# Four modulation rows summed by TensorE between the levels of the triangular inverses

**Profile.** The page is one execution under the profiler, slowest core; times in us unless marked ns, Lnnn a source line. Parts: engine busy times, 40 slices in busy tenths (PEclk is TensorE's granted clock), DMA queues, the critical chain, the costliest instruction groups (busy, mean ns, idle before and its releaser), DMA issues.

```text
span 957.7 us, 9238 instructions; the slowest of 8 cores (934.9 to 957.7 us)
## 1 busy us (share of the span) xinstructions
PE 729.4 (76%) x3120; PEld 462.3 (48%) x3120; DVE 572.5 (60%) x1130; ACT 263.7 (28%) x551; POOL 441.7 (46%) x503
## 2 busy tenths in 40 slices
PE   0689899999898999899996606675875839475667
PEld 0648544455398999886756602232321304132223
DVE  2735759976549998854339583083653829092734
ACT  5412333335434443135330110120212121120221
POOL 6036556620346565410005277456473756557541
PEclk9979999999959999799999757688795968787689
DMA  8944841130422332223186699999999899989993
GB/s 266 308 85 132 260 135 43 38 96 0 106 69 81 98 89 89 88 89 88 45 246 186 206 318 339 334 312 329 316 312 332 280 330 313 334 281 335 327 336 135
DMA packets 71151, 194.05 MB, mean 203 GB/s; under 512 B 10945, under 2 KB 13249, under 8 KB 70977
## 3 DMA queue, kind: packets, MB, share of 16 engines
q0 software_dynamic: 38016, 138.43, 43.9%
q1 hardware_dynamic: 33090, 55.05, 19.2%
HBM read 192.93 MB, written 0.52 MB: 202 GB/s over the span
## 4 chain that ended last, share of the span: by engine, by line
PE 49%; DVE 13%; issue 12%; DMA 11%; POOL 8%; ACT 4%; another core or an unknown queue 3%; SPq 0%; DVEq 0%; ACTq 0%
PE pair L1846 13%; PE pair L1620 12%; POOL arena L1560 8%; DMA arena<-v_tab,idx 6%; PE pair L1135 4%; PE pair L1156 4%; DMA arena<-w_ada 4%; PE pair L1576 3%; PE pair L1450 1%; DVE rows L605 1%; DVE arena L744 1%; DVE top L743 1%; PE pair L1403 1%; DMA arena<-w_in 1%
## 5 line engine op out<-in xcount | busy, mean ns | idle before, releaser
L1620 PE MATMUL pair<-arena,diag 128*128 128x512 f32 x480 | 254.3, 692 | 147.8 <-issue 118.5
L1620 PEld LDWEIGHTS pair<-arena,diag 128*128 128x128 f32 x480 | 103.2, 221 | 298.2 <-issue 289.9
L1560 POOL DMA_INDIRECT arena<-u_tab,idx x128 | 122.0, 953 | 159.0 <-DVE idx L1686 97.1
L1846 PE MATMUL pair<-arena 128*128 128x512 f32 (+3 forms) x560 | 179.1, 480 | 6.1 <-DMA arena<-w_in 4.8
L1560 POOL DMA_INDIRECT arena<-v_tab,idx x128 | 127.0, 992 | 117.0 <-DVE dots L1698 37.0
L1698 DVE CUSTOM_DVE_ANT_0 arena<-arena 128x1024 f32<-128x1024 f32 x128 | 153.7, 1259 | 6.9 <-issue 3.2
L1073 POOL TENSOR_TENSOR arena<-arena,level 128x512 f32<-128x512 f32 x56 | 79.6, 1442 | 122.7 <-PE pair L1135 56.4
L1650 ACT ACTIVATE diag<-ident,act 128x128 f32<-128x128 f32 x120 | 46.0, 399 | 324.7 <-remote 137.9
L1846 PEld LDWEIGHTS pair<-arena 128*128 128x128 f32 x560 | 91.5, 195 | 86.9 <-issue 79.4
L1702 DVE TENSOR_REDUCE gs<-ce 128x1 f32<-128x16 f32 x8 | 1.4, 170 | 177.3 <-ACT ce L1640 94.4
L622 POOL TENSOR_SCALAR arena<-arena,c_sb 128x128 f32<-128x128 f32 x64 | 45.2, 706 | 49.2 <-DMA arena<-w_ada 43.7
(11 more groups left out here) (271 smaller groups left out, 887.5 us busy)
## 6 DMA issues: line engine op xcount, KB each, us to landing
arena<-w_ada SPq DMA_DIRECT2D x10, 2048.0 KB, 11.3
arena<-w_in SPq DMA_DIRECT2D x6, 2048.0 KB, 10.7
arena<-w_query SPq DMA_DIRECT2D x4, 2048.0 KB, 10.1
arena<-x SPq DMA_DIRECT2D x2, 2048.0 KB, 12.7
arena<-w_ada POOLq DMA_DIRECT2D x8, 512.0 KB, 5.0
arena<-w_out SPq DMA_DIRECT2D x2, 2048.0 KB, 8.5
arena<-u_tab,idx POOLq DMA_INDIRECT x128
arena<-v_tab,idx POOLq DMA_INDIRECT x128
```

Of the source, the lines that this page charges most:

```text
L1560: pool.indirect_dma_start(out=ring[n % RING], out_offset=None, in_=(u_tab if kind == "u" else v_tab)[:, :], in_offset=bass.IndirectOffsetO ...
L1620: ins = pe.matmul(bank(hf), diag[n % 4][:, :], v[:, hf * HALF:(hf + 1) * HALF], start=(n == 0), stop=(n == len(on_pe) - 1))
L1846: ins = pe.matmul(b[:, at:at + wd], stationary(kc), moving(kc), start=(kc == 0), stop=(kc == KC - 1))
```

**Timings so far.**

| what | us |
|---|---|
| measured, median of 3 runs | 962.57 (962.09 to 963.02) |
| profiled execution, span of the slowest core | 957.7 |
| TensorE matmuls busy | 729.4 (76%) |
| VectorE busy | 572.5 (60%) |
| GpSimd busy | 441.7 (46%) |
| ScalarE busy | 263.7 (28%) |

**Computes.**

```python
sh1, sc1, g1, sh2, sc2, g2 = jnp.split(jax.nn.silu(c) @ w_ada[l] + b_ada[l], 6, axis=-1)
h = modulate(rms(x), sh1, sc1)
proj = h @ w_in[l]
...
ya = dsa_attention(...)        # index scores, top 256 of the keys, softmax
yb = gated_deltanet(...)       # chunks: T = inverse of (I + Lmat), then a recurrence
mix = jnp.concatenate([ya, yb], axis=-1) @ w_out[l]
x = x + g1[:, None, :] * mix
h = modulate(rms(x), sh2, sc2)
y = peer(h, w_query[l], sub_keys[l], u_tab[l], v_tab[l])   # top 16 experts of 8 heads
x = x + g2[:, None, :] * y
```

**Patch.** The four rows go through TensorE. VectorE copies c once into a tile `cb` in which each of the 8 parts of c is repeated along 128 columns. For each half row TensorE first multiplies the ones with the row of b (which also spreads the bias), then the 8 tiles of `cb` with the 8 tiles of the weights, all into one bank: 9 matmuls of 512 columns. Of the 8 half rows, two belong to each pair of chunks; two matmuls are issued after each of the two products of a level, in the levels 1 to 5. ScalarE copies the two banks back after its copies of level 5, and the transposes of level 6 into the same banks wait for that. All four rows come over the weights' queue in 8 loads of 2 MB, the next one into a slot when the matmuls of the row in it are done. VectorE's and GpSimd's weighing, GpSimd's loads, and the row sums before the attention and in the residual are gone.

```diff
     add("z", whole(w_in, BZ, HALF))
-    for part in ADA_ROWS[:ROW_G2]:
+    for part in ADA_ROWS:
         add(f"row{part}", ada(part))
...
         for i in range(N_ROWS):
-            released[ROWS0 + i] = (row_sum, i + 1)
+            released[ROWS0 + i] = (row_mm, i + 1)
...
-        def row_weigh_dve(dve, step, n, kc):
-
-            w = weights(dve, ROWS0 + n)
-            if n == kc == 0:
-                dve.wait_ge(bg_in, 16)
-            ins = dve.scalar_tensor_tensor(out=row_half(n), in0=w[:, kc, :], scalar=c_sb[:, kc:kc + 1],
-                                           in1=row_half(n), op0=ALU.mult, op1=ALU.add)
-            if kc < KC - 1:
-                step(ins)
+        def row_spread_dve(dve):
+
+            dve.tensor_copy(cb, c_sb[:, :].unsqueeze(2).broadcast_to([P, KC, P])).then_inc(cb_ready, 1)
+
+        ROW_JOBS = [(n, k) for n in range(N_ROWS) for k in range(KC + 1)]
+        ROW_LEVELS, ROW_STEP = (1, 5), 2
+
+        def row_bank(n):
+            return bank(1 + 2 * (n % 2))
+
+        def row_pe(pe, n, k):
+
+            if k == 0:
+                if n == 0:
+                    pe.wait_ge(bg_in, 16)
+                    pe.wait_ge(cb_ready, 1)
+                if n >= 2:
+                    pe.wait_ge(d_inv, n_large(n // 2 - 1, LEVELS, n % 2))
+                pe.matmul(row_bank(n), ones[:, :], row_half(n), start=True, stop=False)
             else:
-                ins.then_inc(row_sum, 1)
-
-        def gate2_pool(pool, step):
-            pool.wait_ge(bg_in, 16)
-            pool.wait_ge(ada_mm, 4)
-            for n, src in enumerate(gate2_segs):
-                if n:
-                    pool.wait_ge(g2_sum, n)
-                pool.dma_start(g2_slot, src).then_inc(g2_in, 16)
-                acc = rows[:, ROW_G2, n * G2_W:(n + 1) * G2_W]
-                pool.wait_ge(g2_in, 16 * (n + 1))
-                for kc in range(KC):
-                    step(pool.tensor_scalar(g2_slot[:, kc, :], g2_slot[:, kc, :], c_sb[:, kc:kc + 1], None, ALU.mult))
-                    ins = pool.tensor_tensor(acc, acc, g2_slot[:, kc, :], ALU.add)
-                    if kc < KC - 1:
-                        step(ins)
-                    else:
-                        ins.then_inc(g2_sum, 1)
-
-        def row_pe(pe, n):
-
-            if n < N_ROWS:
-                pe.wait_ge(row_sum, n + 1)
-            else:
-                pe.wait_ge(g2_sum, (D // G2_W // 2) * (n - N_ROWS + 1))
-            if n >= 2:
-                pe.wait_ge(row_done, n - 1)
-            if n == 1:
-
-                pe.wait_ge(d_inv, n_large(PAIRS - 1, LEVELS, 0))
-            pe.matmul(bank(n % 2), ones[:, :], row_half(n), start=True, stop=True).then_inc(row_mm, 1)
+                w = weights(pe, ROWS0 + n)
+                ins = pe.matmul(row_bank(n), cb[:, k - 1, :], w[:, k - 1, :], start=False, stop=(k == KC))
+                if k == KC:
+                    ins.then_inc(row_mm, 1)
+
+        def rows_pe(pe, p, l, turn_):
+
+            if not ROW_LEVELS[0] <= l <= ROW_LEVELS[1]:
+                return
+            per = 2 * (KC + 1)
+            at = ROW_STEP * (2 * (l - ROW_LEVELS[0]) + turn_)
+            for i in range(at, min(at + ROW_STEP, per)):
+                row_pe(pe, *ROW_JOBS[p * per + i])
 
         def row_act(act, n):
             act.wait_ge(row_mm, n + 1)
-            act.activation(row_half(n), bank(n % 2), ACT.Identity if n // 2 == ROW_SC2 else ACT.Copy,
+            act.activation(row_half(n), row_bank(n), ACT.Identity if n // 2 == ROW_SC2 else ACT.Copy,
...
-                if l < LEVELS:
-                    at = ROWS_STEP * (LEVELS * p + l - ROWS_FROM)
-                    for i in range(max(at, 0), min(at + ROWS_STEP, KC * N_ROWS)):
-                        row_weigh_dve(dve, step, i // KC, i % KC)
...
+                    if l == SMALL_L and x == 1:
+                        row_act(act, 2 * p)
+                        row_act(act, 2 * p + 1)
...
                         ins.then_inc(d_n1, 1)
                     if l > SMALL_L:
+                        if l == SMALL_L + 1:
+                            pe.wait_ge(row_done, 2 * p + x + 1)
                         if n_large(p, l, x) > 2:
                             pe.wait_ge(d_inv, n_large(p, l, x) - 2)
                         for h in range(H4):
                             ins = pe.transpose(bank(2 * x + 1)[:, hcol(h)], inv[x][:, hcol(h)], ident[:, :])
                         ins.then_inc(d_tr, 1)
+                rows_pe(pe, p, l, 0)
...
                         ins = pe.matmul(bank(2 * x)[:, at:at + HALF_P], invT[(2 * p + x) % 4][:, hcol(h)],
                                         n1[x][:, h * HALF_P:(h + 1) * HALF_P], start=True, stop=True)
                     ins.then_inc(d_dx, 1)
+                rows_pe(pe, p, l, 1)
...
             pe.wait_ge(a_pta, A_HEADS)
             pe.wait_ge(a_ptv, A_HEADS)
-            for n in range(ROWS_EARLY, N_ROWS + 2):
-                row_pe(pe, n)
...
         def residual_act(act):
-            for n in range(ROWS_EARLY, 2 * ROW_SH2):
-                row_act(act, n)
             act.wait_ge(x1_done, 2)
             act.activation(square_junk, x_own[:, :], ACT.Square, accum_out=st[:, 0, 8:9]).then_inc(sq_done, 1)
-            for n in range(2 * ROW_SH2, N_ROWS):
-                row_act(act, n)
             act.wait_ge(ms_done, 3)
             act.activation(st[:, 2, 8:9], st[:, 1, 8:9], ACT.Sqrt).then_inc(rt_done, 1)
-            for n in range(N_ROWS, N_ROWS + 2):
-                row_act(act, n)
             for i in range(2):
                 act.wait_ge(h2_mm, i + 1)
...
             score_dve(dve, step)
             dve.wait_ge(score_done, IDX_HEADS)
+            row_spread_dve(dve)
             topk_dve(dve, step, TOPK_ROUNDS[0])
...
             pool.memset(raw[:, :, 0:HIST], 0.0).then_inc(raw_pad, 1)
-            gate2_pool(pool, step)
             delta_pool(pool)
```

More of the change, by code:

```diff
@@ L50 @@
 ADA_ROWS = (2, 4, 3, 5)
-G2_W = P
 def weight_segments(w_ada, w_in, w_out, w_query):
@@ L82, in weight_segments @@
     add("query", whole(w_query, 0, 4 * HALF))
-    gate2 = [cols(w_ada, ADA_ROWS[ROW_G2] * D + i * G2_W, G2_W) for i in range(D // G2_W)]
-    return segs, first, gate2
+    return segs, first
 def layer(nc, x, valid_in, c_col, w_ada, b_col, b_rows, w_in, q_gain_col, k_gain, w_uv, conv_col, a_log,
@@ L179, in layer @@
         dm = score
+        cb = premask[:, :, :]
         squares = relu
@@ L184, in layer @@
         ada_prod = [Region(RCV + i * HALF).take(HALF) for i in range(ADA_ACT)]
-        r = Region(RCV + KC * HALF)
-        g2_slot = r.take(KC, G2_W)
-        RK = r.at
+        RK = RCV + KC * (HALF + P)
         top8 = sb("top8", [P, 8])
@@ L274, in layer @@
         RING = len(ring)
-        segs, seg0, gate2_segs = weight_segments(w_ada, w_in, w_out, w_query)
+        segs, seg0 = weight_segments(w_ada, w_in, w_out, w_query)
         NSEG = len(segs)
@@ L297, in layer @@
         xn_act = sem("xn_act")
-        row_sum = sem("row_sum")
-        g2_in = sem("g2_in")
-        g2_sum = sem("g2_sum")
+        cb_ready = sem("cb_ready")
         row_mm = sem("row_mm")
@@ L331, in layer @@
         ROWS0 = seg0[f"row{ADA_ROWS[0]}"]
-        N_ROWS = 2 * ROW_G2
-        ROWS_EARLY = 2 * ROW_SC2
+        N_ROWS = 2 * len(ADA_ROWS)
         INDEX_AT = 4
@@ L760, in layer @@
         PAIRS = NT // 2
-        ROWS_FROM, ROWS_STEP = 3, 2
         def delta_pairs(pre, level_x, rec):
@@ L774, in delta_pairs @@
                 level_x(p, LEVELS)
-        TAIL = [("rec", OWN - 1, "ks"), ("q", 0), ("rec", OWN - 1, "vn"), ("s", 0), ("rec", OWN - 1, "ds"), ("rows", 0),
+        TAIL = [("rec", OWN - 1, "ks"), ("q", 0), ("rec", OWN - 1, "vn"), ("s", 0), ("rec", OWN - 1, "ds"),
                 ("s", 1), ("rec", OWN, "ks"), ("rec", OWN, "vn"), ("rec", OWN, "o"), ("t", 0), ("s", 2), ("rec", OWN, "n1")]
@@ L990, in pre_act @@
                 act.wait_ge(d_pre, 3 * c + 1)
-                if c == 1:
-                    act.wait_ge(g2_sum, D // G2_W)
-                elif c == 2:
+                if c == 2:
                     act.wait_ge(raw_done, QU + 1)
@@ L1406, in attention_pe @@
             elif kind == "t":
-                if h == 0:
-                    pe.wait_ge(row_done, ROWS_EARLY)
                 pe.wait_ge(a_p, h + 1)
@@ L1474, in residual_dve @@
             dve.wait_ge(x1_done, 2)
-            dve.wait_ge(row_done, 2 * ROW_SH2)
+            dve.wait_ge(row_done, N_ROWS)
             step(dve.tensor_tensor(h2, x_own[:, :], rows[:, ROW_SC2, :], ALU.mult))
@@ L1482, in residual_dve @@
             rsqrt_dve(dve, step, o)
-            dve.wait_ge(row_done, N_ROWS)
             for hf in range(2):
@@ L1591, in search_pe @@
             w = weights(pe, seg0["query"])
-            pe.wait_ge(row_done, N_ROWS + 2)
+            pe.wait_ge(row_done, N_ROWS)
             pe.wait_ge(h2_out, 1)
@@ L1797, in _ @@
                     rec(n, *piece)
-                elif kind == "rows":
```

(7 more changed lines are left out.)

**Estimate beforehand.** The prediction took TensorE to be the limit in the stretch of the triangular inverses. Its terms were 962.6 + 58 (longer stretch) - 4 (row sums) + 1 (spreading c) + 1 (clock) = 1018 us, taken as 1017, range 1000 to 1032 us.

**After the run.** Run time went up by 3.3%.

| | before | after |
|---|---|---|
| measured, median of 4 runs | 962.33 us (960.44 to 963.02) | 992.93 us (989.13 to 1000.29) |
| ratio | | 1.0331, 95% interval 1.0287 to 1.0374 |
| profiled execution, slowest core | 957.7 us | 989.8 us |

The kernel is slower by about 31 us, and the prediction was 1017 us (1000 to 1032), so the slowdown came and was smaller than forecast. Ratios, and what is read from the traces, leave out the executions and dies that the chip held at a lower clock than the others.

What follows compares the result with a forecast made beforehand.

Steps and rivals of the forecast that it cites:

- 62 us of work: Triangular inverses, levels 1 to 5: 72 new TensorE matmuls of 512 columns at 0.86 us each add 62 us.
- VectorE's weighing was mostly hidden: In the inverses, VectorE's 51 us of weighing ran mostly beside TensorE; its removal gives back only some 10 us.
- The first step that failed: how much of TensorE's time was free: In the inverses, only about 11 us of TensorE's 165 us are free, of which 7 us stay idle.
- The step that failed by more: the clock: In the inverses, a longer, denser stretch may meet a low clock level once more: 1 us added on average.
- TensorE's present work in this stretch as 154 us: In the inverses, TensorE's 154 us of present work plus the new matmuls need 216 us of TensorE alone.
- the 59 us by which the prediction had this stretch longer: Stretch of the inverses: 223 us against 165, so 58 us more, and 1 us for a low clock level.
- the row sums and copies that are gone: Before the attention and in the residual, four late row sums go away: 4 us taken off.
- the spreading of c: On VectorE before the selection, spreading c adds 1 us.

**Why the prediction had the direction right and the size wrong.**

What follows is told of the stretch in which the triangular matrices are inverted, from the first product of level 1 to the first score matmul of the attention. On the mean of the 8 cores it took 163.0 us before and 200.3 us after. "Idle" is the part of it in which TensorE was not busy; "lost by the clock" is one minus the granted clock, times the length.

**What makes the kernel slower.** The rows on TensorE are 72 matmuls of 512 columns, 0.86 us each, so 62 us of work on the engine that was already busy for 151 of the 163 us of this stretch. The trace shows 60 us more of it at full clock, and in the chain of what ended last pieces of 1.77 us for two matmuls, each following straight on the one before. With every second term of c left out, the kernel took 968.1 us, and with all of them left out, only the sums of the bias and all the loads kept, 950.0 us, against 992.9 us: the last 32 terms cost 26.2 us of the stretch, 0.82 us each. This is the main cause, and the prediction had it.

**VectorE's weighing was mostly hidden.** The prediction read from the chain that only about 10 us of its 51 us would come back. The 51 us, put back beside the matmuls on data that nobody reads, lengthened the stretch by 6.1 us (200.3 to 206.4 us). Without the matmuls its removal was worth at most 13.5 us. So this held for VectorE; GpSimd's weighing of g2 was not put back by itself, and what it cost is not shown.

**The first step that failed: how much of TensorE's time was free.** The prediction said "I estimate that 7 us of idle time stay", and took 4 us back from idle time. The stretch had 12.2 us of idle time on the mean of the cores, and 1.5 us stayed: 10.7 us given back, 6.7 us more than it took. Both changes closed waits: with the weighing still on VectorE and the matmuls added 6.5 us were idle, without the weighing and with only 8 of the 72 matmuls 4.5 us.

**The step that failed by more: the clock.** The prediction said "a longer and denser stretch may meet a low level once more", and added 1 us. It took TensorE's present work in this stretch as 154 us, the busy time as it was, so all that the low clock cost before stayed in it. But 12.4 us of it came back: 15.7 us were lost by the clock before, 3.3 us after. TensorE alone, first on the slowest core before, then on the slowest core after:

```profile
core 5: us, PE busy (x), PEclk, DMA share, GB/s
262.00:282.00 20.00, 18.83 (x91) 0.53 0.32 100
...
391.00:411.00 20.00, 19.06 (x97) 0.57 0.31 106
```

```profile
core 3: us, PE busy (x), PEclk, DMA share, GB/s
263.00:283.00 20.00, 19.70 (x93) 0.77 0.32 103
...
391.00:411.00 20.00, 20.00 (x140) 1.00 0.36 111
```

The products with which the low stretches begin, two of core 5 before and one of core 3 after (in brackets TensorE's wait before them, and what ended it):

```profile
262.29 2.89 PE L1135 MATMUL pair<-arena 128*128 128x64 f32 x16 [3.81 <-DVE arena L903]
...
391.94 3.02 PE L1135 MATMUL pair<-arena 128*128 128x64 f32 x16 [3.57 <-DVE arena L907]
...
263.30 3.65 PE L1114 MATMUL pair<-arena 128*128 128x64 f32 x16 [3.80 <-DVE arena L882]
```

On core 5 before, both low stretches begin after TensorE had waited for VectorE: 3.8 us for the last convolution and the transpose behind it, and 3.6 us from 388 us on, where VectorE's chain holds the preparation of a chunk and, from 377 us on, several weighings. After, the first wait is the same, but the clock came back sooner, and the second wait is gone. Waits alone do not settle it, though. Without the weighing and with only 8 of the matmuls, TensorE was idle for 4.5 us and 11.7 us were lost by the clock; with the weighing and all 72 matmuls it was idle for 6.5 us, and 4.1 us were lost. So the new matmuls gave back most of the clock: 11.6 of the 12.4 us with the weighing still there, 8.4 us without it. The relief of VectorE gave the rest, 0.8 to 4.0 us.

The Trainium skill, "TensorE: Matmul & The Clock Gate", section "HAM oscillation — how this bites in real kernels", tells of waits for transfers that the pauses between bursts put TensorE back to half its clock, and that work without such pauses keeps it at full clock. By that rule the trace agrees in where the low stretches begin; but from 391 to 411 us TensorE was busy for 19.06 of 20 us on core 5, and the mean clock was 0.57.

Both terms together are the miss: 6.7 and 13.4 us are 20 of the 22 us between the 59 us by which the prediction had this stretch longer (58, and 1 for the clock) and the 37.3 us measured.

**Who gave it back.** Of the 62 us of new work 25 did not show in the length of the stretch. Both the matmuls (by filling waits) and the relief of VectorE gave them back, and the shares hang on the order. With VectorE loaded as before, the 72 matmuls cost 43.4 us and gave back 18.6 us by filling (5.7 idle, 11.6 clock, 1.3 not placed); the removal of the weighing then gave 6.1 us. The other way round the weighing's removal gave up to 13.5 us and the matmuls' filling about 11 us. A wait that both can close is counted once.

**The smaller terms.** From the end of the inverses to the search the time fell from 70.2 to 68.1 us on every core, the row sums and copies that are gone; the prediction took off 4 us. It added 1 us for the spreading of c; that is one copy of 0.69 us at 89.4 us, for which nobody waited. It had nothing for the early part; the inverses began 3.4 us sooner on the mean. The two kernels in which GpSimd loaded g2 early began them at 264.0 and 266.1 us, four without those loads at 259.5 to 261.1 us, and the transfers of w_in landed after 10.7 us before and 9.5 us after. That the loads were in their way is a reading of this; it was not tried by itself. The part after the search was 3.8 us longer on the mean, but it ranged from 445.9 to 453.0 us over kernels that do the same there, and no cause is shown for it. The slowest cores differ by 32.1 us in the two traces, the means by 35.7 us: core 5 before was further above its mean than core 3 after. The prediction's terms as written add up to 1018.6 us, where it took 1017; that explains nothing of the miss.

**What to carry to other kernels.**

Before moving work from a loaded but hidden engine to the one that sets the pace, price it on that engine in full: here 62 us came in, and 25 us came back. But count what can come back in two parts, idle time and clock: sum one minus the granted clock over the stretch, and look in the trace whether the low levels follow waits. Here matmuls of 512 columns between the products returned most of that loss too, and the first half of the terms cost two thirds of the second (17.7 us against 26.2 us). Where the hidden work stands counts as well: six weighings more between the pairs cost 17 to 22 us, while taking the weighings away from there and putting three at a time before each of the levels 1 to 5, without any new matmul, made the stretch 6.3 us longer.

**What the runs showed that was not expected.**

- The low clock outlasted the wait that came before it. On core 5 before, 16 records of 64 columns took 2.89 to 3.41 us from 262.3 to 277.0 us, in place of 1.73, though they followed one another, and the smaller matmuls behind them were slow until about 283 us. On core 3 after, with the 512-column matmuls among them, the matmuls ran at full clock from 273.0 us on (four records in 1.77 us). The same wait of 3.8 us had come before both. These are the slowest cores; on the mean of the 8 cores, added up from windows of 10 us, 5.8 us were lost by the clock in the first 36 us of the stretch before and 3.6 us after, and in the rest of it 10.2 us before and nothing after.
- VectorE's weighing took 0.75 us by itself and up to 1.66 us in the chains beside GpSimd's masks, and GpSimd's masks in turn 1.44 us on average before and 1.31 us after, when the weighing was gone. The Trainium skill, "SBUF — State Buffer", section "SBUF: two separate sides", says that a VectorE instruction with two inputs in SBUF and a GpSimd one that reads SBUF keep each other from a shared port, one waiting for the whole of the other. The weighing has two such inputs, and the trace agrees in that each is slower beside the other; that one waits for the whole of the other, no run here shows.
- Costs on VectorE's chain between the pairs are not linear: 48 weighings beside the matmuls cost 6 us, 54 of them 23 us on two cores and 28 us on two others, since the longer wait also dropped the clock.
